# Input projections on unscaled turned rows, with the first norm's roots applied when the banks are emptied

### Which function is being tuned?

```python
def _rmsnorm(x, g):
    xf = x.astype(jnp.float32)
    y = xf * lax.rsqrt(jnp.mean(xf * xf, axis=-1, keepdims=True) + EPS) * g.astype(jnp.float32)
    return y.astype(x.dtype)
...
    h = _rmsnorm(x, norm1)
    gq, gk, gv, gr, glr, mq, mk, mv, mo, mi, mf = _split_proj(h @ w_in)
    log_a = jax.nn.log_sigmoid((glr @ w_gla_a + b_gla_a).astype(f32)) / GLA_TAU
```

### What was edited?

The transposes read x as it was loaded, each tile after its own load; the scaling in place is gone. The order of the first loads, squares and splits changes: the first weight piece is loaded ahead of the second x tile, and VectorE splits pieces 0 and 1. Roots are taken three tiles at a time. For each row block VectorE makes three diagonal matrices from the roots, TensorE multiplies them by a matrix of ones, which leaves every row's root on all partitions, and VectorE copies the result to `rows_rstd`. Transposed tiles are multiplied by it when they are taken, all by VectorE; row tiles are multiplied by the per-partition root in the operation that takes them. Three takes of the first block stand behind its copy, transposed tiles have two store slots where they had four, and in the next stage the last take is VectorE's. Buffers are placed at fixed offsets.

```diff
 def front_memory(nc):
...
-        ("gap", [P, 216], F32), ("t_out", [P, 4, RBW], F32), ("ss", [P, RT], F32), ("rstd", [P, RT], F32),
...
+        (70656, "ones", [P, P], F32), (72160, "t_out", [P, T_SLOTS, RBW], F32), (75232, "rows_rstd", [P, RB, RBW], F32),
...
+LATE_TAKEN = [("t", 0, 0), ("t", 1, 0), ("t", 2, 0)]
+T_SLOTS = 2
...
-    order = [("sums", 0), ("w", 0), ("w", 1), ("turn", 0, 0), tile(0, 0), ("w", 2), ("sums", 1), tile(1, 0), tile(2, 0),
-             ("w", 3), ("scale", 1), ("turn", 1, 0), tile(3, 0), ("w", 4), ("turn", 1, 1), ("sums", 2), ("scale", 2), gate(0),
-             gate(1), ("turn", 2, 0), tile(0, 1), ("turn", 2, 1), ("w", 5)]
-    order += [gate(2), tile(1, 1), ("ranks",), tile(2, 1)] + [("z", 0, rb) for rb in range(RB)] + [tile(3, 1)]
+    order = [("square", 0), ("w", 0), ("square", 1), ("turn", 0, 0), ("w", 1), ("square", 2), tile(0, 0), ("w", 2), ("sums", 0),
+             ("square", 3), ("square", 4), ("square", 5), tile(1, 0), ("w", 3), ("sums", 1), tile(2, 0), ("rstd", 0),
+             ("turn", 1, 0), tile(3, 0), ("w", 4), ("turn", 1, 1), ("square", 6), ("square", 7), ("square", 8), gate(0), ("rstd", 1),
+             gate(1), ("turn", 2, 0), ("sums", 2), tile(0, 1), ("turn", 2, 1), ("w", 5), tile(1, 1), ("rstd", 2)]
+    order += [gate(2), ("ranks",), tile(2, 1)] + [("z", 0, rb) for rb in range(RB)] + [tile(3, 1)]
...
+def taking_order(order):
+
+    out = [x for x in order if x not in LATE_TAKEN]
+    at = out.index(("rstd", 0)) + 1
+    return out[:at] + LATE_TAKEN + out[at:]
...
 def front_entries(order):
...
-        if x[0] in ("gate", "z", "cols", "flip"):
+        if x[0] in ("gate", "t", "z", "cols", "flip"):
             out.append((x, "dve"))
-        elif x[0] == "t":
-            out.append((x, "act" if second else "dve"))
...
-        load_x(0, JR)
+        load_x(0, 1)
+        load(0)
         sp.dma_start(cols[:, :], a["cols"]).then_inc(g["const_loaded"], 16)
-        load(0)
+        load_x(1, JR)
         load(1)
         load_x(JR, 2 * JR)
-        for x in order:
+        for x in taking:
...
         def roots(rb):
-            for r in range(rb * JR, rb * JR + JR):
-                s = slice(r, r + 1)
-                pool.wait_ge(g["summed"], r + 1)
...
+            s = slice(rb * JR, (rb + 1) * JR)
+            pool.wait_ge(g["summed"], (rb + 1) * JR)
+            pool.tensor_scalar(ss[:, s], ss[:, s], 1.0 / D, EPS, ALU.mult, ALU.add).then_inc(g["shifted"], 1)
+            pool.wait_ge(g["powered"], 1)
+            pool.wait_ge(g["shifted"], rb + 1)
+            pool.tensor_tensor(rstd[:, s], ss[:, s], power[:, s], ALU.pow).then_inc(g["rooted"], 1)
...
-            elif x[0] == "w":
+            elif x[0] == "w" and x[1] >= 2:
+                if x[1] == 2:
+                    pool.wait_ge(g["piece_split"], 2)
                 lo(x[1])
...
-        def sums(rb):
...
+        def square(r):
+            act.wait_ge(x_loaded[r], 16)
+            if r:
+                act.wait_ge(g["summed"], r)
+            act.activation(masks[:, 0:D], x_rows[:, r, :], ACT.Square, accum_out=ss[:, r:r + 1]).then_inc(g["summed"], 1)
...
-        def scale_last(rb):
...
             elif name == "gate":
                 rb = x[2]
-                act.wait_ge(g["filled"], ring.filled(x))
-                act.activation(low_rank[:, rb * RBW:(rb + 1) * RBW], ring.bank(x)[:, 0:RBW], ACT.Copy)\
+                act.wait_ge(g["gate_scaled"], rb + 1)
+                act.activation(low_rank[:, rb * RBW:(rb + 1) * RBW], gate_rows, ACT.Copy)\
                    .then_inc(g["ranks_hi"], 1)
...
-                act.activation(sig[:, :], ring.bank(x), ACT.Sigmoid).then_inc(g["sig_ready"], 1)
+                act.activation(sig[:, :], ring.bank(x), ACT.Sigmoid, scale=rstd[:, u:u + 1]).then_inc(g["sig_ready"], 1)
...
-            elif name == "t" and ring.taken(x)[0] == "act" and x != LAST_UNIT:
...
         def turn(rb, half):
...
                 for j in range(JR):
-                    pe.wait_ge(g["scaled"], j + 1)
+                    pe.wait_ge(x_loaded[j], 16)
...
-            pe.wait_ge(g["scaled"], JR + rb * (JR - 1))
-            pe.wait_ge(g["scaled_act"], rb)
+            pe.wait_ge(g["rstd_copied"], rb)
+            for j in range(JR):
+                pe.wait_ge(x_loaded[rb * JR + j], 16)
...
+        def spread(rb):
+            pe.wait_ge(g["powered"], 2)
+            pe.wait_ge(g["lo_done"], KD * (rb + 1))
+            pe.wait_ge(g["diag_made"], rb + 1)
+            pe.matmul(bank[3][:, 0:RBW], ones[:, :], rows_rstd[:, rb, :], start=True, stop=True).then_inc(g["spread"], 1)
...
-        def scale(rb):
...
+        def diagonals(rb):
+            if rb == 0:
+                dve.wait_ge(g["ident_loaded"], 16)
+            dve.wait_ge(g["rooted"], rb + 1)
+            dve.tensor_tensor(rows_rstd[:, rb, :].rearrange("p (j f) -> p j f", j=JR), ident.unsqueeze(1).to_broadcast([P, JR, P]),
+                              rstd[:, rb * JR:(rb + 1) * JR].unsqueeze(2).to_broadcast([P, JR, P]), ALU.mult)\
+               .then_inc(g["diag_made"], 1)
+
+        def take_rstd(rb):
+            dve.wait_ge(g["spread"], rb + 1)
+            dve.tensor_copy(rows_rstd[:, rb, :], bank[3][:, 0:RBW]).then_inc(g["rstd_copied"], 1)
+            dve.wait_ge(g["rstd_copied"], rb + 1)
+
+        def lo(i):
+            dve.wait_ge(g["piece_hi"], i + 1)
+            dve.tensor_tensor(w_lo[:, i, :], raw[:, i, :], w_hi[:, i, :].bitcast(F32), ALU.subtract).then_inc(g["piece_split"], 1)
...
         def gates(x):
             rb = x[2]
-            src = ring.bank(x)
+            src = gate_rows
+            dve.wait_ge(g["filled"], ring.filled(x))
+            if rb:
+                dve.wait_ge(taken["dve"], ring.taken(("gate", 0, rb - 1))[1])
+            dve.tensor_tensor(src, ring.bank(x)[:, 0:RBW], rows_rstd[:, rb, :], ALU.mult).then_inc(g["gate_scaled"], 1)
...
-            elif name == "t" and ring.taken(x)[0] == "dve":
+            elif name == "t" and x != LAST_UNIT:
...
-                dve.tensor_copy(tout[:, slot, :], ring.bank(x)[:, 0:RBW]).then_inc(taken["dve"], 1)
+                dve.tensor_tensor(tout[:, slot, :], ring.bank(x)[:, 0:RBW], rows_rstd[:, x[2], :], ALU.mult)\
+                   .then_inc(taken["dve"], 1)
...
-                    dve.tensor_copy(nout[:, slot, :], ring.bank(x)).then_inc(taken["dve"], 1)
+                    dve.tensor_scalar(nout[:, slot, :], ring.bank(x), rstd[:, x[2]:x[2] + 1], None, ALU.mult)\
+                       .then_inc(taken["dve"], 1)
```

More of the change, by code:

```diff
@@ L128, in front_memory @@
 def front_memory(nc):
-    return Memory(nc, "p", [
-        ("arena", [P, ARENA], F32), ("masks", [P, N_MASKS], F32), ("sig", [P, 512], F32), ("n_out", [P, 2, 512], F32),
-        ("w_decay", [P, 2 * P], F32), ("w_decay_parts", [P, 2 * P], F32R),
-        ("gap", [P, 216], F32), ("t_out", [P, 4, RBW], F32), ("ss", [P, RT], F32), ("rstd", [P, RT], F32),
-        ("rstd_h", [P, RT, H], F32), ("h1T_hi", [P, KD, ROWS], F32R), ("h1T_lo", [P, KD, ROWS], F32R)])
+    return placed_memory(nc, "p", [
+        (0, "arena", [P, ARENA], F32), (60000, "masks", [P, N_MASKS + 6], F32), (64384, "sig", [P, 512], F32),
+        (66432, "n_out", [P, 2, 512], F32), (70528, "ss", [P, 16], F32), (70592, "rstd", [P, 16], F32),
+        (70656, "ones", [P, P], F32), (72160, "t_out", [P, T_SLOTS, RBW], F32), (75232, "rows_rstd", [P, RB, RBW], F32),
+        (79872, "h1T_hi", [P, KD, ROWS], F32R), (116736, "h1T_lo", [P, KD, ROWS], F32R)])
 def back_memory(nc):
@@ L222, in gate_memory @@
 def gate_memory(nc):
-    return Memory(nc, "g", [("gap", [P, RT * D + 2 * EXT + 2 * ROWS], F32), ("low_rank", [P, ROWS], F32R)])
+    return Memory(nc, "g", [("gap0", [P, RT * D + 2 * EXT + 2 * ROWS], F32), ("low_rank", [P, ROWS], F32R),
+                            ("gap1", [P, 1608], F32), ("w_decay", [P, 2 * P], F32), ("w_decay_parts", [P, 2 * P], F32R)])
 class Early:
@@ L607, in front_entries @@
 def front_entries(order):
-    second = False
     out = []
     for x in order:
-        second = second or x[:2] == ("n", 1)
-        if x[0] in ("gate", "z", "cols", "flip"):
+        if x[0] in ("gate", "t", "z", "cols", "flip"):
             out.append((x, "dve"))
-        elif x[0] == "t":
-            out.append((x, "act" if second else "dve"))
         elif x[0] == "n":
@@ L635, in front @@
     tout, nout, sig, masks, arena = (mem[n] for n in ("t_out", "n_out", "sig", "masks", "arena"))
-    wa, wa_parts, low_rank = mem["w_decay"], mem["w_decay_parts"], mem_r["low_rank"]
+    wa, wa_parts, low_rank = mem_r["w_decay"], mem_r["w_decay_parts"], mem_r["low_rank"]
+    ones, rows_rstd, gate_rows = mem["ones"], mem["rows_rstd"], mem["sig"][:, 0:RBW]
     G_AT, GATE_UNIT = W_ORDER.index(PC_GATE), W_ORDER.index(PC_GATE) % N_UNITS_W
     RANK_AT = (H, 32 + H, 64)
-    ss, rstd, rstd_h = mem["ss"], mem["rstd"], mem["rstd_h"]
+    ss, rstd, rstd_h = mem["ss"], mem["rstd"], ssq[:, :, H:2 * H]
     def carve(at, *shapes):
@@ L668, in front @@
```

(69 more changed lines are left out.)

2 lines of the change are left out of this document (removed).

### What does the profiler show before the change?

How to read it: one execution, slowest core, us unless ns; L and a number is a source line. 1 busy time by engine, 2 the same in 40 slices (tenths; PEclk the granted TensorE clock), 3 DMA queues, 4 the chain that set the end, 5 groups by cost and what they waited for, 6 DMA issues and landing times.

```text
span 1386.3 us, 23506 instructions
## 1 busy us (share of the span) xinstructions
PE 1338.6 (97%) x9135; PEld 1210.5 (87%) x9135; DVE 852.2 (61%) x1446; ACT 553.7 (40%) x1087; POOL 631.1 (46%) x595
## 2 busy tenths in 40 slices
PE   7999999999999999997999999999999989999997
PEld 6988888889998788877999999999999967788775
DVE  4444130457552455697766667666766687787876
ACT  6341142224331235564434444444444453232326
POOL 5130442447652335544444444434444476546645
PEclk9999999999999999999999999999999999999999
DMA  6222632334335946221221323223221474433323
GB/s 247 72 82 84 214 99 92 100 132 158 127 111 190 316 156 210 92 91 40 84 98 65 109 92 105 79 81 118 85 98 65 172 258 177 144 118 133 134 111 137
DMA packets 94014, 175.89 MB, mean 127 GB/s; under 512 B 8215, under 2 KB 50867, under 8 KB 93391
## 3 DMA queue, kind: packets, MB, share of 16 engines
q1 hardware_dynamic: 93759, 174.32, 36.4%
q10 hardware_dynamic: 144, 0.07, 0.0%
HBM read 119.37 MB, written 54.99 MB: 126 GB/s over the span
## 4 chain that ended last, share of the span: by engine, by line
PE 86%; DVE 6%; issue 2%; DMA 2%; POOL 2%; ACT 2%; SPq 1%; DVEq 0%; POOLq 0%; ACTq 0%
PE banks L110 16%; PE banks L112 15%; PE banks L111 15%; PE banks L93 11%; PE banks L95 10%; PE banks L94 10%; PE banks L2071 1%; PE banks L1263 1%; DMA m_o_in<-scratch_pN 1%; DVE d_x L3149 1%; DVE d_u_lo L2897 1%; POOL d_w_lo L2886 1%; PE banks L1320 1%; PE banks L1338 1%; PE banks L2054 1%
## 5 line engine op out<-in xcount | busy, mean ns | idle before, releaser
L339 POOL TENSOR_TENSOR w_lo<-w_raw,w_hi 128x512 fp32r<-128x512 f32 x89 | 129.4, 1468 | 189.2 <-ACT w_hi L334 189.2
L2886 POOL TENSOR_TENSOR d_w_lo<-e_w_lo,d_w_hi 128x512 fp32r<-128x512 f32 x88 | 130.1, 1512 | 92.9 <-DVE e_w_lo L2869 57.0
L110 PE MATMUL banks<-f_t_hi,w_hi 128*128 128x256 f32 (+1 forms) x496 | 146.9, 296 | 5.9 <-ACT f_u L2442 3.9
L111 PE MATMUL banks<-f_t_lo,w_hi 128*128 128x256 f32 (+1 forms) x496 | 146.4, 295 | 0.0
L112 PE MATMUL banks<-f_t_hi,w_lo 128*128 128x256 f32 (+1 forms) x496 | 146.2, 295 | 0.0
L968 POOL TENSOR_TENSOR w_lo<-w_raw,w_hi 128x1024 fp32r<-128x1024 f32 x33 | 79.1, 2412 | 134.2 <-ACT w_hi L1045 134.2
L110 PE MATMUL banks<-d_w_hi,d_u_hi 128*128 128x512 f32 x308 | 123.7, 402 | 9.0 <-DVE d_x L3149 8.1
L110 PE MATMUL banks<-f_b_hi,w_hi 128*128 128x320 f32 (+1 forms) x424 | 125.4, 296 | 1.7 <-POOL w_lo L339 1.1
L112 PE MATMUL banks<-f_b_hi,w_lo 128*128 128x320 f32 (+1 forms) x424 | 125.1, 295 | 0.0
L111 PE MATMUL banks<-f_b_lo,w_hi 128*128 128x320 f32 (+1 forms) x424 | 125.1, 295 | 0.0
L3149 DVE TENSOR_TENSOR d_x<-banks,d_x 128x1024 f32<-128x1024 f32 x96 | 101.8, 1083 | 35.3 <-PE banks L112 34.9
(11 more groups left out here) (347 smaller groups left out, 3506.0 us busy)
## 6 DMA issues: line engine op xcount, KB each, us to landing
w_raw<-in_w SPq DMA_DIRECT2D x81, 512.0 KB, 4.7
e_u_lo<-scratch_blocks SPq DMA_DIRECT2D x22, 896.0 KB, 6.3
e_w_lo<-in_w SPq DMA_DIRECT2D x22, 512.0 KB, 4.5
scratch_pN<-p_n_out SPq DMA_DIRECT2D x36, 256.0 KB, 2.1
scratch_pT<-p_t_out SPq DMA_DIRECT2D x36, 192.0 KB, 1.9
scratch_blocks<-f_kept SPq DMA_DIRECT2D x22, 256.0 KB, 2.0
scratch_blocks<-f_ends SPq DMA_DIRECT2D x22, 256.0 KB, 2.6
p_arena<-in_x SPq DMA_DIRECT2D x9, 512.0 KB, 5.9
```

The costliest lines, as they stand in the source:

```text
L110: pe.matmul(out, stat[0], mov[0], start=start, stop=False, skip_group_check=True)
L111: pe.matmul(out, stat[0], mov[1], start=False, stop=False, skip_group_check=True)
L339: pool.tensor_tensor(lo, self.unit_source(n), hi.bitcast(F32), ALU.subtract).then_inc(self.unit_split, 1)
L2886: pool.tensor_tensor(lo[:, x, :], self.mem_raw[f"w{i % 3}_lo"][:, x, :], hi[:, x, :].bitcast(F32), ALU.subtract)\
```

### What were the times without the change?

| what | before |
|---|---|
| time, median of 3 runs | 1384.2 us (1383.65 to 1384.87) |
| profiled execution: its time / its span | 1388.2 us / 1386.3 us |
| TensorE (PE) busy | 1338.6 us, 97% |
| VectorE (DVE) busy | 852.2 us, 61% |
| ScalarE (ACT) busy | 553.7 us, 40% |
| GpSimd (POOL) busy | 631.1 us, 46% |
| PE busy in the first 15 us | 4.75 us |
| DVE busy, 320 to 360 us | 27.95 us |
| DVE busy, 360 to 400 us | 29.55 us |

### What did the forecast say?

TensorE was taken to set the pace, by its stream's start, content and gaps; -0.3 + 1.0 - 1.7 + 0.2 = -0.8 us gave 1383.4 us, 8 in 10 within 1379.0 to 1387.4.

### What happened to the run time?

The kernel now needs 1.3% more time.

| | before | after |
|---|---|---|
| time, median | 1384.53 us (4 runs, 1383.65 to 1387.37) | 1403.76 us (4 runs, 1399.52 to 1409.34) |
| ratio after / before | | 1.0129, 95% interval 1.0107 to 1.0151 |
| span of the profiled execution | 1386.3 us | 1405.0 us |
| PE busy | 1338.6 us | 1349.1 us |
| DVE busy | 852.2 us | 867.3 us |

What follows compares the result with a forecast made beforehand.

Steps and rivals of the forecast that it cites:

- the 24 late takes: Late takes moved from ScalarE to VectorE, two store slots for four: TensorE's waits should mostly vanish, 0.2 us lost.
- The stated way to slower: TensorE idle before the copy, VectorE takes blocked in the mixer stage: 4 us more, ending at 1387.4 us; slower 0.24.
- The start: Before the second row block's turn: first matmul 4.3 us earlier, mostly given back waiting for copied roots; 0.3 us gained.
- The spreads: Two further spreads of the roots on TensorE after the second turn, 0.33 us each to double that: 1.0 us lost.
- The gate's swap: Gate block 2 behind another tile removes most of a 2.0 us wait for a lo half: 1.7 us gained.
- The sum of the front: Terms for second turn, spreads and swap, up to the attention stage: -0.3 + 1.0 - 1.7 us.

### Why was the prediction wrong?

The forecast was 1383.4 us, 0.8 us faster than before; measured was a loss of 19.2 us, ratio 1.0129.

- **The step that failed: "the 24 late takes that move from ScalarE to VectorE, with two store slots for four, should mostly vanish ... I put 0.2 us lost."** This is the main cause of the loss, and the move alone is enough: with nothing but these takes moved to VectorE, as plain copies and with four slots, the kernel before took 1406.02 us, ratio 1.0146. The attention stage, 141.2 us between its first and last output matmul, grew to 161.5 us in the changed kernel. TensorE waited four times, 11.7 us in all, for a bank that held a finished tile, and the granted clock fell to 0.50 in or behind the waits, which cost up to 10.2 us more.
- **Why that step looked safe and was not.** It argued from 0.9 us of waits for takes on VectorE. That was measured while ScalarE took the late ones, so it says nothing of a take that stands behind some 14 us of VectorE's score, query and exponent work while TensorE needs the bank in less. VectorE had the time (from 320 to 360 us it was busy for 29.30 us, against 27.95 before). The queue's order was at fault, not the load: with the same takes on VectorE, ahead of the exponents instead of behind them, the kernel took 1383.92 us, ratio 0.9981, and VectorE was busy for 30.28 of these 40 us.
- **The two slots did no harm.** The kernel before with two slots alone, ScalarE still taking the late tiles: 1385.12 us, ratio 0.999 (0.9975 to 1.0005).
- **The stated way to slower was right in kind and too small in size.** It named idle TensorE and VectorE takes in this stage, blocked behind two slots, and priced the whole at 4 us. The blocked takes came to 20.3 us with the half clock that went with them, by their queue and not by the slots, and the half clock was not priced at all.
- **The start was right in size, in part by luck.** Forecast: a lead from the earlier first matmul, given back to 0.3 us by the second turn, because the copied roots wait for GpSimd's second roots behind its split of weight piece 3. Measured: the second turn at 27.47 us (forecast 27.6, before 27.87), along that chain from the piece's arrival on (21.5 us, forecast near 21). But the piece's load began only at 17.23 us, when VectorE's split of piece 1 had freed the slot, where the forecast had it queue behind twelve transfers. And the trace of before that both the forecast and this comparison rest on holds a delay by chance: with GpSimd's first split moved behind VectorE's third scaling, the kernel before, x still scaled in place, begins its second turn at 26.48 us, earlier than the changed one. The first matmul came at 12.54 us instead of the forecast 10.8: the last turn began near the forecast 9 us, at 8.80, but its 16 transposes took 3.68 us.
- **The spreads cost a little more**: 1.0 us forecast for two, 0.64 us of TensorE's stream each measured, so 1.3 us; the forecast had 0.33 us each to double that.
- **The gate's swap was right.** Putting the third gate tile behind the next transposed tile was to gain 1.7 us; the swap alone makes the kernel before 0.18% faster (ratio 0.9982, 1.2 to 3.6 us by its interval), and 2.1 us where GpSimd's split no longer delays the start (1384.43 to 1382.30 us). Without the swap the unscaled turns bring nothing that can be measured (0.9997 with the takes mended).
- **The sum of the front left out the clock.** Second turn, spreads and swap were forecast to gain 1.0 us together; the changed kernel came to the attention stage 2.7 us earlier. In the two traces the clock between 45 and 80 us went from 0.95 to 1.00, some 1.75 us that no term had. That part comes and goes: with the same wait of 2.0 us in it, the kernel before with the split moved kept 1.00 there.

So the change consists of a swap of two tiles that gains, unscaled turns that break even, and a move of 23 takes (the 24th is the next stage's) that loses 20 us.

### What carries over to other kernels?

When the emptying of a PSUM bank moves to another engine, the question is not whether that engine has time but what stands ahead of the take in its queue at the moment TensorE needs the bank; lay the longest block of that engine's work beside the number of free banks times the fill time (a way to look drawn from this one kernel, not tested on another). If the take has to be on that engine, put it in between two parts of the block: here up to two takes per step, placed one group of instructions earlier, undid the whole loss. And price more than the wait itself: here 11.7 us of waits came with up to 10.2 us of lost clock, though not every wait of some 2 us did so.

### What did the runs show of the hardware?

- VectorE's scaling of a 128x1024 fp32 tile in SBUF by a column took 0.75 us alone and 2.83 us when it began 0.07 us behind a GpSimd subtraction of the same size (2.56 us each); in the trace with only the gate's swap, whose start is the same program, it began 0.08 us ahead of one and took 0.75 us. A wait that puts the split behind the scaling made the kernel 0.17% faster (0.9983, 0.9971 to 0.9995). So a race of under 0.1 us decides over some 1.6 us of the start (first projection matmul at 15.11 or 13.55 us). The Trainium skill, GPSIMD Engine Reference, section Specifications, lists GpSimd's SBUF interfaces as shared with VectorE and in contention with certain VectorE instructions; the trace agrees for this one, with 2.83 against 0.75 us.
- In the wait of 4.6 us TensorE's granted clock fell to 0.51 while the engine stood still (334.0 to 336.3 us); behind the wait of 2.6 us it fell after the matmuls had gone on (0.50 from 314 to 316 us). In the kernel whose only such wait was 1.0 us, the windows from 280 to 440 us kept 1.00.
- A wait of some 2 us does not always bring the fall. The same wait of 2.0 us went with 0.79 (50 to 56 us) in the kernel before and with 1.00 (48 to 60 us) in that kernel with GpSimd's split moved; a wait of 2.3 us that ended near 403 us was followed by 0.56 (403 to 410 us) in the changed kernel and by 1.00 (400 to 420 us) in the kernel before with the late takes on VectorE.
- Left open: between 200 and 280 us the mean clock was 0.96 before and after, and 1.00 in the kernel before with GpSimd's split moved, without a wait of TensorE in any of these records. It lies ahead of the stage compared here; why it comes and goes was not tested. It is worth up to 3.2 us (0.04 of 80), as much as the small gains of the front, so these rest on the medians of the timed runs and not on one trace.
